# Two causal convolutions read their input from a zero-padded SBUF tile instead of PSUM

### What is the reference?

```python
def _causal_dwconv(x, w):
    k, c = w.shape
    return lax.conv_general_dilated(
        x, w[:, None, :].astype(x.dtype), window_strides=(1,), padding=[(k - 1, 0)],
        dimension_numbers=("NWC", "WIO", "NWC"), feature_group_count=c)

def _gated_deltanet(q, k, v, gate, a, b, conv_w, a_log, dt_bias, norm_w):
    qkv = jax.nn.silu(_causal_dwconv(jnp.concatenate([q, k, v], axis=-1), conv_w))   # 4 taps, 1536 channels
...
def _conv_glu_mlp(x, w_up, conv_w, w_down):
    hdn = jnp.einsum('bsd,df->bsf', x, w_up)
    hdn = _causal_dwconv(hdn, conv_w)                                                # 3 taps, 5632 channels
    g, u = jnp.split(hdn, 2, axis=-1)
    return jnp.einsum('bsf,fd->bsd', jax.nn.silu(g) * u, w_down)
```

### What does the change do?

Each conv's scaled input goes to an SBUF tile of width S + 4 whose columns 0 to 2 hold zeros; the data lie from column 3 on. The taps read that tile at offsets 3, 2, 1, 0 and write all 512 columns, where they read a PSUM bank and wrote 511, 510 and 509. The zeros are written once: by GpSimd at the start (one more count on ones_ready) and by VectorE ahead of the gated loop. As banks 4 and 5 are not read by `conv_tile` any more, TensorE's wait for the twelfth conv ahead of the sums of squares is gone.

```diff
+        PAD = at("pad", [P, 2, S + 4], F32, AR + 120832)
...
+        PADF = at("pad_f", [P, 4, S + 4], F32, 32768)
...
+            nc.gpsimd.memset(PAD[:, :, 0:3], 0.0).then_inc(ones_ready, 1)
...
-            act.wait_ge(ones_ready, 4)
+            act.wait_ge(ones_ready, 5)
...
-                x = PS[:, 4 + u % 2, :]
-                v.tensor_tensor(x, PS[:, u % 4, :], RSTD[:, :], MUL).then_inc(bank_free, 1)
+                x = PAD[:, u % 2, :]
+                v.tensor_tensor(x[:, 3:3 + S], PS[:, u % 4, :], RSTD[:, :], MUL).then_inc(bank_free, 1)
                 dve.wait_ge(bank_free, u + 1)
-                step(v.tensor_scalar(d, x, GCW[:, 3, t:t + 1], None, MUL))
-                for i in (2, 1, 0):
-                    by = 3 - i
-                    ins = v.scalar_tensor_tensor(out=d[:, by:S], in0=x[:, 0:S - by], scalar=GCW[:, i, t:t + 1],
-                                                 in1=d[:, by:S], op0=MUL, op1=ADD)
-                    if i > 0:
-                        step(ins)
-                    else:
-                        ins.then_inc(conv_ready, 1)
+                step(v.tensor_scalar(d, x[:, 3:3 + S], GCW[:, 3, t:t + 1], None, MUL))
+                for i in (2, 1):
+                    step(v.scalar_tensor_tensor(out=d, in0=x[:, i:i + S], scalar=GCW[:, i, t:t + 1],
+                                                in1=d, op0=MUL, op1=ADD))
+                v.scalar_tensor_tensor(out=d, in0=x[:, 0:S], scalar=GCW[:, 0, t:t + 1], in1=d,
+                                       op0=MUL, op1=ADD).then_inc(conv_ready, 1)
...
             dve.wait_ge(half_done, 2 * U3)
+            step(v.memset(PADF[:, :, 0:3], 0.0))
...
-                    x = PS[:, 4 + j, :]
+                    x = PADF[:, j, :]
...
-                    v.tensor_tensor(x, PS[:, j, :], RSTD[:, :], MUL).then_inc(bank_free, 1)
+                    v.tensor_tensor(x[:, 3:3 + S], PS[:, j, :], RSTD[:, :], MUL).then_inc(bank_free, 1)
                     dve.wait_ge(bank_free, i * 4 + (M3 + j + 1))
-                    step(v.tensor_scalar(d, x, w[2], None, MUL))
-                    step(v.scalar_tensor_tensor(out=d[:, 1:S], in0=x[:, 0:S - 1], scalar=w[1], in1=d[:, 1:S],
+                    step(v.tensor_scalar(d, x[:, 3:3 + S], w[2], None, MUL))
+                    step(v.scalar_tensor_tensor(out=d, in0=x[:, 2:2 + S], scalar=w[1], in1=d,
                                                 op0=MUL, op1=ADD))
-                    ins = v.scalar_tensor_tensor(out=d[:, 2:S], in0=x[:, 0:S - 2], scalar=w[0], in1=d[:, 2:S],
+                    ins = v.scalar_tensor_tensor(out=d, in0=x[:, 1:1 + S], scalar=w[0], in1=d,
                                                  op0=MUL, op1=ADD)
...
-            pe.wait_ge(ones_ready, 4)
+            pe.wait_ge(ones_ready, 5)
...
-                    pe.wait_ge(conv_ready, 12)
```

### What does the profiler show before the change?

How to read it: one execution, slowest core, us unless ns; L and a number is a source line. 1 busy time by engine, 2 the same in 40 slices (tenths; PEclk the granted TensorE clock), 3 DMA queues, 4 the chain that set the end, 5 groups by cost and what they waited for, 6 DMA issues and landing times.

```text
span 1117.5 us, 16217 instructions
## 1 busy us (share of the span) xinstructions
PE 1095.7 (98%) x5926; PEld 881.2 (79%) x5926; DVE 681.1 (61%) x963; ACT 462.3 (41%) x811; POOL 496.8 (44%) x371
## 2 busy tenths in 40 slices
PE   9999999999999999999999999999998999999996
PEld 7786877788788888888888888877777678888775
DVE  5974986425756666666631223459554867886963
ACT  6436321445743222223323334255543444335554
POOL 4445241132644445444454444433265375533533
PEclk9999999999999999999999999999999899999998
DMA  9953522331232323232233324321142312221222
GB/s 244 135 83 63 73 54 39 106 84 38 77 113 76 113 75 113 85 102 90 98 104 104 104 86 142 113 76 38 38 113 76 93 45 71 77 70 44 78 74 76
DMA packets 101723, 97.29 MB, mean 87 GB/s; under 512 B 4897, under 2 KB 95777, under 8 KB 101281
## 3 DMA queue, kind: packets, MB, share of 16 engines
q1 hardware_dynamic: 101376, 95.97, 31.6%
q10 hardware_dynamic: 288, 0.52, 0.2%
HBM read 94.38 MB, written 2.10 MB: 86 GB/s over the span
## 4 chain that ended last, share of the span: by engine, by line
PE 89%; DVE 5%; issue 2%; ACT 2%; DMA 1%; POOL 1%; SPq 0%; DVEq 0%; ACTq 0%
PE ps L1912 25%; PE ps L1913 25%; PE ps L1914 25%; PE ps L2458 4%; PE ps L2119 1%; DVE conv L1750 1%; DMA raw<-in_w_in 1%; PE ps L2393 1%; PE ps L2404 1%; PE ps L2305 1%; PE ps L2287 1%; DVE tt L1332 1%; DVE x_a L1220 1%; PE ps L2381 1%; POOL w_lo L536 1%
## 5 line engine op out<-in xcount | busy, mean ns | idle before, releaser
L536 POOL TENSOR_TENSOR w_lo<-raw,w_hi 128x512 fp32r<-128x512 f32 (+1 forms) x330 | 447.6, 1369 | 594.4 <-ACT w_hi L649 583.8
L649 ACT ACTIVATE w_hi<-raw 128x512 fp32r<-128x512 f32 (+1 forms) x330 | 197.2, 618 | 242.2 <-PE ps L1914 224.7
L1912 PE MATMUL ps<-x_a,w_hi 128*128 128x512 f32 x624 | 252.9, 405 | 8.1 <-issue 3.8
L1913 PE MATMUL ps<-x_a,w_hi 128*128 128x512 f32 x624 | 244.3, 391 | 0.0
L1914 PE MATMUL ps<-x_a,w_lo 128*128 128x512 f32 x624 | 244.2, 391 | 0.0
L1912 PE MATMUL ps<-x_b,w_hi 128*128 128x512 f32 x416 | 162.5, 391 | 0.1
L1913 PE MATMUL ps<-x_b,w_hi 128*128 128x512 f32 x416 | 161.9, 389 | 0.0
L1914 PE MATMUL ps<-x_b,w_lo 128*128 128x512 f32 x416 | 161.9, 389 | 0.0
L1912 PEld LDWEIGHTS ps<-x_a,w_hi 128*128 128x128 f32 x624 | 117.8, 189 | 43.4 <-issue 13.9
L1914 PEld LDWEIGHTS ps<-x_a,w_lo 128*128 128x128 f32 x624 | 117.7, 189 | 25.3
L1913 PEld LDWEIGHTS ps<-x_a,w_hi 128*128 128x128 f32 x624 | 117.9, 189 | 24.8 <-issue 2.2
(11 more groups left out here) (357 smaller groups left out, 1542.9 us busy)
## 6 DMA issues: line engine op xcount, KB each, us to landing
raw<-in_w_up SPq DMA_DIRECT2D x44, 512.0 KB, 4.3
raw<-in_w_in SPq DMA_DIRECT2D x31, 512.0 KB, 8.0
raw<-in_c_w_in SPq DMA_DIRECT2D x24, 512.0 KB, 4.6
raw<-in_a_w_in SPq DMA_DIRECT2D x18, 512.0 KB, 4.9
raw<-in_w_down SPq DMA_DIRECT2D x16, 512.0 KB, 4.4
raw<-in_w_out SPq DMA_DIRECT2D x8, 512.0 KB, 4.1
raw<-in_c_w_out SPq DMA_DIRECT2D x8, 512.0 KB, 4.2
raw<-in_w_down SPq DMA_DIRECT2D x8, 384.0 KB, 3.4
```

The source lines that it names most:

```text
L536: nc.gpsimd.tensor_tensor(ring_half(WL, n), raw_half(n), f32(ring_half(WH, n)), SUB) \
L649: nc.scalar.activation(ring_half(WH, n), raw_half(n), ACT.Copy).then_inc(w_hi, 1)
L1912: mm(out, w_hi_, x_hi_, start=first, stop=False)
L1913: mm(out, w_hi_, x_lo_, start=False, stop=False)
```

### How long did it take before?

| what | value |
|---|---|
| median of 3 runs | 1119.52 us (1118.94 to 1119.7) |
| profiled execution | 1119.7 us, span 1117.5 us |
| busy share of the span | TensorE 98%, weight loads 79%, VectorE 61%, ScalarE 41%, GpSimd 44% |
| 30 to 65 us (first projection) | of 35.00 us: TensorE 35.00, VectorE 32.03, GpSimd 15.02 |
| 65 to 110 us | of 45.00 us: TensorE 44.59, VectorE 23.20, GpSimd 24.39 |
| 400 to 500 us (gated loop) | of 100.00 us: TensorE 100.00, VectorE 64.84, ScalarE 31.42, GpSimd 46.99 |
| chain that ended last | TensorE 89%, VectorE 5%, ScalarE 2%, issue 2%, GpSimd 1%, DMA 1% |

### What was predicted before the run?

TensorE was taken to bound both stages, with VectorE's time free until its buffers run out. The sum was 1119.5 + 2.5 (gated loop) + 1.5 (first projection) = 1123.5 us, range 1118.8 to 1133.0.

### What happened to the run time?

New time over old: 1.0151, so slower.

With the change the kernel took 1136.64 us (median of 4 runs, 1135.33 to 1136.99) against 1119.61 us before on the same chip: a ratio of 1.0151, with a 95% interval of 1.0139 to 1.0164. It is 17.0 us slower. The profiled execution has a span of 1134.3 us, against 1117.5 us.

A forecast was written before the change was run, and what follows sets the result against it.

The forecast's parts named there:

- Steps with both large sources in SBUF collide with GpSimd's w_lo: Both convs: a shifted step beside w_lo was put at 1.78 us against 0.74 undisturbed; a meeting costs up to 1.1 us.
- The first step of each conv gains 0.33 us: Both convs: the one-source first step drops from 0.75 to 0.42 us with its data in SBUF.
- About 1.5 us more for a tile of the loop: Gated loop: 6 us more a pass against 4.9 us idle; about 2 to 3 us reach TensorE over 10 passes.
- In the first projection each of twelve tiles takes about 1 us longer: First projection: VectorE, already busy 32.0 of 35 us, finishes the last conv some microseconds later.
- ScalarE's norms are late behind the last conv: End of first projection: after 2 to 3 us of slack, TensorE waits 1 to 2 us once.
- The term of 1.5 us in the sum: First projection: the sum's entry for TensorE's single wait of 1 to 2 us behind late norms.
- The dropped wait gives nothing back: Ahead of the sums of squares: removing TensorE's wait saves nothing, as TensorE did not stand there.
- the memsets cost well under 1 us: Padding zeros written for both convs: well under 1 us.
- The forecast's strongest way to the other side: Gated loop: 4.9 us idle a pass absorbs all meetings, giving 1119.7 us; chance of a time within 0.2%: 0.38.

### Why the prediction went the right way and was far too small

The main cause: the padded tile moved the second large source of 36 conv steps of the first projection and of 88 conv steps of the gated loop into SBUF, where GpSimd reads and writes at the same time, and the two engines then wait for each other. The same steps with the padded SBUF input kept and the running sum in PSUM took 0.76 us beside GpSimd instead of up to 1.73 us, and the whole kernel took 1120.31 us, a ratio of 1.0005 to before (0.9996 to 1.0015), where the change took 1136.64 us, a ratio of 1.0151.

- **Steps with both large sources in SBUF collide with GpSimd's w_lo, and each meeting costs up to 1.1 us.** Right in kind, and the price was lower: a met step of the loop took 1.55 us at the median, 0.8 us more. In the loop 44 steps each of the two kinds took a mean of 1550 and 1174 ns instead of 750, which is 0.80 and 0.42 us more, and w_lo a mean of 1489 ns, where an undisturbed one takes 1293 ns.

- **The first step of each conv gains 0.33 us.** Nearly right for an undisturbed one: 490 ns at the median against 751 ns, a gain of 0.26 us. It meets w_lo as well, and its mean in the loop is 675 ns, so only 0.08 us is left.

- **About 1.5 us more for a tile of the loop, 6 us in a pass, against 4.9 us of VectorE's idle time, so that some tenths of a microsecond a pass reach TensorE through late w_hi and w_lo, 2 to 3 us in all.** The route was named rightly; its size failed. Two meetings at the full 1.1 us, less 0.33, would be 1.9 us a tile, and 1.5 was taken; measured were 0.80 + 0.42 - 0.08, about 1.15 us. For a pass that is (68.2 + 51.6 + 29.7 - 3 × 33.0) / 11 = 4.6 us a pass. That is less than the idle time of 4.9 us, and yet the pass grew by 0.9 us, from 21.8 to 22.7 us, about 9.5 us over the loop. The failing step is the comparison of added work with idle time, from which the 2 to 3 us were taken. VectorE was not full: it still waited 13.2 us for TensorE in the loop, 1.2 us a pass. The limit was latency round a ring: conv, silu or product, ScalarE's rounding, then in the same queue the next two w_hi, then w_lo, then TensorE. The first w_lo of a pair is needed for the second half of a unit. Before the change it was ready 0.7 to 1.8 us ahead (done at 440.9, 445.7, 450.7 and 457.1 us, the weight loads that need it at 441.65, 447.09, 452.53 and 457.97 us), and one or two stalls of 0.8 us use up the smaller of these. With ScalarE's w_hi moved ahead of the gate step, and nothing else changed from the kernel after, the pass went back to 21.8 us and the kernel to 1127.06 us, although VectorE's shifted steps took even longer, 1634 and 1340 ns in the mean. That run shows the route.

- **In the first projection each of twelve tiles takes about 1 us longer.** Nearly right. The conv steps took 46.0 us instead of 36.0 us in all, 0.83 us a tile. Three small steps ahead of the third tile, which the change does not touch, met GpSimd too: two scalings of the rotary table took 1.78 us each instead of 0.69, and a cast 1.29 instead of 0.41 us.

- **ScalarE's norms are late behind the last conv, and after 2 to 3 us of slack TensorE waits 1 to 2 us once.** Wrong in the route and in the size. TensorE did not wait for the norms: it went from its last matmul ahead of them, at 93.30 us, straight into their sums of squares at 93.52 us. The first to run out were the PSUM banks. Units 12 to 15 are computed as a group that fills four banks at once, and its fourth block needs the bank that the scaling step of tile 11, counted from 0, frees. Before the change that step ended at 81.24 us and the block began at 82.39 us, 1.2 us of slack; now the step ended at 87.60 us. TensorE stood 1.45 and 3.41 us, with three matmuls between the two waits. Its granted clock was then 0.50 of 2.4 GHz, and 12 matmuls followed each other at 0.43 instead of 0.23 us: about 2.4 us more. Together that is 7.3 us of the 7.7 us by which the sums of squares began late. With the padded tile in the first projection alone the kernel took 1128.0 us against 1119.38 us, with waits of 1.33 and 3.40 us and the same fall of the clock. The step that failed is the slack: it was taken at the norms, as 2 to 3 us, while the banks had only 1.2 us. The term of 1.5 us in the sum measured 7.5 us.

- **The dropped wait gives nothing back, and the memsets cost well under 1 us.** Right. Before the change TensorE went from a matmul at 85.56 us straight into the sums of squares at 85.79 us, so the wait ahead of them held up nothing. The kernel with its sum in PSUM has both memsets and took the time of before, and the loop's memset took 0.07 us.

- **The forecast's strongest way to the other side**, that idle time absorbs the meetings and the time stays within 0.2%, did not come true. As busy time the loop's meetings did fit, 4.6 us into 4.9 us; the order on ScalarE decided.

What stays open: with the padded tile in one conv alone, the medians gave losses of 8.6 us (first projection) and 10.2 us (loop), against 7.5 and 9.5 us by the traces of the whole change. About 1 us of that lies ahead of the place of the loss: in the kernel with only the loop changed, the loop's first conv step started at 334.2 us instead of 333.0 (the profiled run was the slowest of its four), and from there to the last tile it lost 9.4 us. That the fall of the clock follows from the two waits is argued from the order of events. The three kernels with the two waits (the change, the padded tile in the first projection alone, and the change with ScalarE's w_hi moved ahead) all show 0.50 from 88 to 92 us; the two without them (the padded tile in the loop alone, and the sum in PSUM) keep 1.00 there. A kernel with the waits but no fall was not tried.

### What carries over to other kernels?

Before an operand of a VectorE step is moved from PSUM to SBUF, look at what GpSimd does in that stretch: a step with one PSUM source passed beside it at 0.76 us, the same step with two SBUF sources took up to 1.73 us. Then do not compare the added time with the idle time; follow the result of the slowed step round to the engine that bounds the stage, through every in-order queue that it shares with other work, and take the smallest slack on that way, here 0.7 us. And where the bounding engine takes several buffers at once, the slack is that of the last of them at that moment.

### What did the runs show of the hardware?

- A VectorE step of 128x512 in fp32 with two SBUF sources beside a GpSimd operation on SBUF takes 1.55 to 1.8 us instead of 0.75, and the GpSimd operation up to 1.75 us instead of 1.29. One waits for the other: a w_lo that began 0.2 us ahead of a shifted step kept its 1.29 us while the step took 1.64 us, and the w_lo behind it, begun during that step, took 1.75 us. The Trainium skill, SBUF — State Buffer, section "Who interferes with whom", says that the shared port pair is an exclusive lock and that the order of issue decides who blocks. The durations here agree.
- A one-source step of VectorE (the conv's first tap) collides as well when source and destination are both in SBUF: it took 490 ns undisturbed and up to 1.09 us in the loop beside w_lo. With its destination in PSUM it took 755 ns at the median and at most 758 ns. So the faster form is also the one that can be held up.
- TensorE waited 1.45 and 3.41 us with three matmuls between; from the second wait on the granted clock read 0.50, until 92 us, and it was back at 1.00 from 94 us on.
